# Softmax sums as four 128x32 products per two steps, their reciprocals on 32 partitions, and B's softmax split over GpSimd, ScalarE and VectorE

**Profile.** The page is one execution under the profiler, slowest core; times in us unless marked ns, Lnnn a source line. Parts: engine busy times, 40 slices in busy tenths (PEclk is TensorE's granted clock), DMA queues, the critical chain, the costliest instruction groups (busy, mean ns, idle before and its releaser), DMA issues.

```text
span 613.5 us, 10590 instructions; the slowest of 8 cores (604.1 to 613.5 us)
## 1 busy us (share of the span) xinstructions
PE 483.9 (79%) x3014; PEld 192.7 (31%) x3014; DVE 366.5 (60%) x728; ACT 418.0 (68%) x736; POOL 145.9 (24%) x96
## 2 busy tenths in 40 slices
PE   0108459786979988988988988988988987887994
PEld 0005235343423333333333333333333332332441
DVE  0014747867115766666766666766666766675675
ACT  0030555242378999989999989999999889952432
POOL 4400703433401122122222132122132224220000
PEclk9997788797989999999999999999999999998998
DMA  8997392144711112112313112213116367848785
GB/s 111 185 211 182 102 239 64 44 159 128 138 24 27 27 27 53 27 27 40 56 26 52 28 27 36 44 26 53 27 28 112 66 98 70 112 80 280 273 306 211
DMA packets 72243, 58.69 MB, mean 96 GB/s; under 512 B 54602, under 2 KB 61514, under 8 KB 71420
## 3 DMA queue, kind: packets, MB, share of 16 engines
q1 hardware_dynamic: 63996, 44.29, 28.4%
q0 software_dynamic: 8192, 13.73, 15.3%
HBM read 48.12 MB, written 10.50 MB: 96 GB/s over the span
## 4 chain that ended last, share of the span: by engine, by line
PE 53%; ACT 13%; DVE 12%; DMA 10%; issue 9%; SPq 1%; POOL 0%; DVEq 0%; POOLq 0%; ACTq 0%
PE psum L651 11%; ACT big L810 9%; PE psum L617 8%; PE psum L603 8%; PE psum L703 7%; DMA big<-x 7%; PE psum L619 6%; PE psum L549 4%; DMA big<-big 3%; PE psum L679 2%; DVE big L934 2%; PE psum L585 2%; DVE big L981 2%; DVE big L1035 2%; DVE big L980 1%
## 5 line engine op out<-in xcount | busy, mean ns | idle before, releaser
L810 ACT ACTIVATE big<-psum 128x1024 bf16<-128x1024 f32 x256 | 247.1, 1020 | 8.4 <-PE psum L604 7.3
L451 POOL TENSOR_TENSOR big<-big 128x1536 bf16<-128x1536 f32 (+1 forms) x32 | 84.4, 2638 | 251.3 <-DVE big L1049 251.3
L1035 DVE CUSTOM_DVE_ANT_0 big<-psum,big 128x384 f32<-128x384 f32 (+1 forms) x128 | 75.9, 593 | 77.6 <-PE psum L679 76.6
L603 PE MATMUL psum<-big 64*128 64x512 bf16 x256 | 84.0, 379 | 37.6 <-ACT big L810 35.9
L617 PE MATMUL psum<-big 128*64 128x512 bf16 x256 | 100.2, 391 | 4.8 <-DVE big L981 3.9
L618 PE MATMUL psum<-big 128*64 128x512 bf16 x256 | 100.7, 393 | 0.0
L620 PE MATMUL psum<-big 128*64 128x512 bf16 x256 | 97.6, 381 | 0.0
L619 PE MATMUL psum<-big 128*64 128x512 bf16 x256 | 97.5, 381 | 0.0
L651 PE MATMUL psum<-big 128*128 128x512 bf16 x352 | 91.6, 383 | 0.0
L604 PE MATMUL psum<-big 64*128 64x512 bf16 x256 | 85.3, 385 | 0.0
L824 ACT ACTIVATE big<-big 128x384 f32<-128x384 f32 (+1 forms) x128 | 77.5, 606 | 5.3 <-DVE big L1035 4.7
(11 more groups left out here) (110 smaller groups left out, 668.9 us busy)
## 6 DMA issues: line engine op xcount, KB each, us to landing
big<-x SPq DMA_DIRECT2D x32, 512.0 KB, 6.4
out<-big SPq DMA_DIRECT2D x16, 512.0 KB, 3.6
big<-w_ada POOLq DMA_DIRECT2D x6, 1024.0 KB, 15.9
big<-w_col POOLq DMA_DIRECT2D x13, 256.0 KB, 9.8
big<-big SPq DMA_DIRECT2D x80, 32.0 KB, 2.9
scr<-row SPq DMA_DIRECT2D x1, 2048.0 KB
big<-w_out POOLq DMA_DIRECT2D x8, 256.0 KB, 6.1
big<-scr SPq DMA_DIRECT2D x1, 1536.0 KB, 8.9
```

What stands on the lines that cost most here:

```text
L451: e.tensor_tensor(out=P4[hb][:, :, jsl], in0=s4[hb][:, :, jsl], in1=den[:, i0:i0 + 4].unsqueeze(2).broadcast_to([128, 4, 128 * (c1 - c0)]) ...
L603: e.matmul(bank(sL), QKA[lo, 4, ksl], QKA[lo, hp, qsl], start=True, stop=True)
L810: e.activation(out=PT[i % 4], in_=psum[:, sL:sL + 2, :], func=AF.Exp, scale=0.125).then_inc(s_exp, 1)
L1035: e.tensor_tensor_reduce(out=s4[hb][:, h % 4, jsl], in0=bank(7)[:, 0:128 * (c1 - c0)], in1=BT[:, h, jsl], scale=-0.125, scalar=nsink[:, h: ...
```

**Timings so far.**

- time, median of 3 runs: 614.87 us
- the profiled execution's own time: 615.03 us
- its span, slowest core / fastest core: 613.5 / 604.1 us
- granted TensorE clock, slowest core: 0.960 of full speed
- busy: TensorE / ScalarE / VectorE / GpSimd: 483.9 / 418.0 / 366.5 / 145.9 us
- the same from 300 to 350 us (50 us): 45.80 / 46.73 / 35.15 / 12.35 us

**Reference program.**

```python
h = rms_norm(x, g_pre) * (1 + scale) + shift               # (8, 2048, 1024)
qa, ka, va, ga, qb, kb, vb, gb = split(h @ w_in)           # 8 query heads and 2 kv heads of 64, for A and for B
qa, ka = axial_rope(rms_norm(qa)), axial_rope(rms_norm(ka))
# A: every query against all 2048 keys
oa = softmax(qa @ ka.T * 0.125) @ va * silu(ga)
# B: 128-query blocks against 384 keys, |distance| <= 128
s = where(valid, qb @ kb.T * 0.125 + bias, -1e30)
m = maximum(max(s), sink)
e = exp(s - m)
p = e / (sum(e) + exp(sink - m))
ob = p @ vb * silu(gb)
y = concat([oa, ob]) @ w_out
out = x + gate * rms_norm(y, g_post)
```

**Patch.** It has five parts. (1) A's sums: the ones matrix is cut to 32 columns, and the sums of two iterations and two heads are four products into the four 32-partition quarters of bank 5, so that each head's sum stands in two parts. (2) The sums go from row 0 of each quarter to DRAM, come back over 32 partitions, are added and inverted there, and go through DRAM again, spread over all partitions. (3) The two products of the post step move from VectorE to GpSimd. (4) B's exponential: GpSimd subtracts the maximum of each head, one ScalarE instruction takes the exponential of four heads, and VectorE sums them. (5) GpSimd's norm is four instructions with a scalar per partition in place of one with a broadcast operand. B's softmax runs two to three steps later in the programs.

```diff
--- before.py
+++ after.py
@@ -81,6 +81,8 @@
     row_t = nc.dram_tensor("row", [8, 512], F32, kind="Internal")
     scr_t = nc.dram_tensor("scr", [8, 128, 512], F32, kind="Internal")
     scr_d = scr_t.ap()
+    sum_t = nc.dram_tensor("sums", [4, 512], F32, kind="Internal")
+    rec_t = nc.dram_tensor("recs", [2, 512], F32, kind="Internal")
 
     wada_v = wada_d.rearrange("c p (k n) -> c p k n", k=8)
     wcol_v = wcol_d.rearrange("c p (k n) -> c p k n", k=8)
@@ -200,6 +202,8 @@
         PT = [bf16v(o_A + i * 512, 512).rearrange("p (u q) -> p u q", u=2) for i in range(4)]
         Os = f32v(o_A + 2048, 512)
         Rs = f32v(o_A + 2560, 512)
+        sums = ropec[0:32, 0:64]
+        recs = ropec[0:32, 64:96]
         etmp = [f32v(o_A + 3072 + i * 512, 512) for i in range(2)]
         xg = [f32v(o_X + i * 512, 512) for i in range(2)]
         s4 = [f32v(o_B + i * 1536, 1536).rearrange("p (h j) -> p h j", h=4) for i in range(2)]
@@ -234,6 +238,7 @@
         d_slot = [sem(f"d_slot{i}") for i in range(12)]
         d_wo = [sem(f"d_wo{i}") for i in range(8)]
         d_shuf = [sem(f"d_shuf{i}") for i in range(12)]
+        d_s1, d_s2, d_r1, d_r2 = sem("d_s1"), sem("d_s2"), sem("d_r1"), sem("d_r2")
         d_ptb = [sem(f"d_ptb{i}") for i in range(2)]
         d_xr = [sem(f"d_xr{i}") for i in range(3)]
         d_out = [sem(f"d_out{i}") for i in range(3)]
@@ -249,7 +254,7 @@
         s_g1, s_gr, s_g2, s_gg = sem("s_g1"), sem("s_gr"), sem("s_g2"), sem("s_gg")
         s_bqk, s_ttr, s_bts, s_bex, s_bes = sem("s_bqk"), sem("s_ttr"), sem("s_bts"), sem("s_bex"), sem("s_bes")
         s_bden, s_br, s_bn, s_bpv, s_bo = sem("s_bden"), sem("s_br"), sem("s_bn"), sem("s_bpv"), sem("s_bo")
-        s_bp0 = sem("s_bp0")
+        s_bp0, s_bsh, s_pp = sem("s_bp0"), sem("s_bsh"), sem("s_pp")
         s_y, s_ysq, s_yln, s_yrstd, s_yt, s_yadd = sem("s_y"), sem("s_ysq"), sem("s_yln"), sem("s_yrstd"), sem("s_yt"), sem("s_yadd")
 
 
@@ -351,7 +356,9 @@
             e.dma_start(out=GG[0:1, :], in_=gpost_d).then_inc(d_gpost, 16)
             for n in range(NT):
                 for hb in range(2):
-                    e.wait_ge(s_bn, 2 * n + hb + 1)
+                    if hb == 1:
+                        sp_sums(e, n)
+                    e.wait_ge(s_bn, 4 * (2 * n + hb) + 4)
                     if n == 0:
                         e.wait_ge(s_bp0, hb + 1)
                     if n >= 2:
@@ -369,6 +376,16 @@
                     e.dma_start(out=xr[tb % 3], in_=x_v[tb + 3]).then_inc(d_xr[tb % 3], 16)
             for i in range(3):
                 e.wait_ge(d_out[i], 16 * len(range(i, NT, 3)))
+
+        def sp_sums(e, g):
+            e.wait_ge(s_apc, 2 * g + 1)
+            e.dma_start(out=sum_t.ap(), in_=Rs[0:97:32, :]).then_inc(d_s1, 16)
+            e.wait_ge(d_s1, 16 * (g + 1))
+            e.dma_start(out=sums.rearrange("p (r j) -> p r j", r=4), in_=sum_t.ap().rearrange("r (p j) -> p r j", j=16)).then_inc(d_s2, 16)
+            e.wait_ge(s_ap, 2 * g + 2)
+            e.dma_start(out=rec_t.ap().rearrange("u (p j) -> p u j", j=16), in_=recs.rearrange("p (u j) -> p u j", u=2)).then_inc(d_r1, 16)
+            e.wait_ge(d_r1, 16 * (g + 1))
+            e.dma_start(out=Rs, in_=bass.AP(rec_t, 0, [[512, 2], [0, 64], [1, 512]])).then_inc(d_r2, 16)
 
         def sp_shuffle(e, r, nt):
             tsl = slice(nt * 512, (nt + 1) * 512)
@@ -407,14 +424,22 @@
                 e.dma_start(out=wslot[SLOT_GB[i]], in_=wcol_v[9 + i]).then_inc(d_slot[SLOT_GB[i]], 16)
                 if i < 3:
                     e.dma_start(out=wslot[SLOT_GA[i]], in_=wcol_v[5 + i]).then_inc(d_slot[SLOT_GA[i]], 16)
-            for n in range(NT):
-                for hb in range(2):
-                    pool_b_norm(e, n, hb)
-                    if n >= 13 and n < 15:
-                        for ch in (4 * (n - 13) + 2 * hb, 4 * (n - 13) + 2 * hb + 1):
-                            if ch == 4:
-                                e.wait_ge(s_g2, 2)
-                            e.dma_start(out=woslot[SLOT_WO[ch]], in_=wout_v[:, ch, :]).then_inc(d_wo[ch], 16)
+            for m in range(nM + 3):
+                if m < nM:
+                    pool_b_shift(e, m // 8, m % 8)
+                if m >= 8 and m % 8 == 5:
+                    pool_a_post(e, m // 8 - 1)
+                if m < 6 or m % 4 != 2:
+                    continue
+                n, hb = (m - 6) // 8, (m - 6) // 4 % 2
+                pool_b_norm(e, n, hb)
+                if n >= 13 and n < 15:
+                    for ch in (4 * (n - 13) + 2 * hb, 4 * (n - 13) + 2 * hb + 1):
+                        if ch == 4:
+                            e.wait_ge(s_g2, 2)
+                        e.dma_start(out=woslot[SLOT_WO[ch]], in_=wout_v[:, ch, :]).then_inc(d_wo[ch], 16)
+                if hb == 0:
+                    continue
                 if n == 4:
                     e.wait_ge(s_f, number[("ga", 0, 3)] + 1)
                     e.dma_start(out=wslot[SLOT_GA[3]], in_=wcol_v[8]).then_inc(d_slot[SLOT_GA[3]], 16)
@@ -425,6 +450,7 @@
                     e.wait_ge(s_f, number[("gb", 3, 3)] + 1)
                     e.wait_ge(s_g1, 1)
                     e.dma_start(out=wgate, in_=wada_v[5]).then_inc(d_wgate, 16)
+            pool_a_post(e, 15)
 
         def pool_rope(e, r):
             a, b = t1[r % 2], t2[r % 2]
@@ -448,8 +474,25 @@
                 e.memset(P4[hb][:, :, 0:128], 0.0).then_inc(s_bp0, 1)
             if n >= 1:
                 e.wait_ge(d_ptb[hb], 16 * n)
-            e.tensor_tensor(out=P4[hb][:, :, jsl], in0=s4[hb][:, :, jsl], in1=den[:, i0:i0 + 4].unsqueeze(2).broadcast_to([128, 4, 128 * (c1 - c0)]),
-                            op=ALU.mult).then_inc(s_bn, 1)
+            for h in range(4):
+                e.tensor_scalar(out=P4[hb][:, h, jsl], in0=s4[hb][:, h, jsl], scalar1=den[:, i0 + h:i0 + h + 1], scalar2=1.0,
+                                op0=ALU.mult, op1=ALU.mult).then_inc(s_bn, 1)
+
+        def pool_b_shift(e, n, h):
+            c0, c1 = keys(n)
+            t = s4[h // 4][:, h % 4, 128 * c0:128 * c1]
+            e.wait_ge(s_ttr, 8 * n + h + 1)
+            e.tensor_scalar(out=t, in0=t, scalar1=-1.0, scalar2=nm[:, 8 * n + h:8 * n + h + 1], op0=ALU.mult, op1=ALU.add).then_inc(s_bsh, 1)
+
+        def pool_a_post(e, g):
+            hp, qc = g // 4, g % 4
+            qsl = slice(qc * 512, (qc + 1) * 512)
+            e.wait_ge(d_r2, 16 * (g + 1))
+            e.wait_ge(s_apc, 2 * g + 2)
+            e.wait_ge(s_gt, gate_number[("ga", hp, qc)] + 1)
+            e.tensor_tensor(out=Rs, in0=Rs, in1=GT[:, hp, qsl], op=ALU.mult).then_inc(s_pp, 1)
+            e.wait_ge(s_pp, 2 * g + 1)
+            e.tensor_tensor(out=GT[:, hp, qsl], in0=Os, in1=Rs, op=ALU.mult).then_inc(s_pp, 1)
 
 
         def pe_program(e):
@@ -497,8 +540,7 @@
                     pe_a_qk(e, 2 * m + 2)
                     pe_a_qk(e, 2 * m + 3)
                 pe_b_qk(e, m // 8, m % 8)
-                pe_a_pv(e, 2 * m)
-                pe_a_pv(e, 2 * m + 1)
+                pe_a_pv(e, m)
                 for k, a, b, part in work[m]:
                     if k == "bpv":
                         pe_b_pv(e, a)
@@ -603,21 +645,22 @@
             e.matmul(bank(sL), QKA[lo, 4, ksl], QKA[lo, hp, qsl], start=True, stop=True)
             e.matmul(bank(sU), QKA[hi, 4, ksl], QKA[hi, hp, qsl], start=True, stop=True).then_inc(s_qk, 1)
 
-        def pe_a_pv(e, i):
-            hp, qc, kb = itersA[i]
-            g = i // NT
-            pt = PT[i % 4]
-            st, sp_ = (kb == 0), (kb == NT - 1)
-            if i == 0:
+        def pe_a_pv(e, m):
+            g = 2 * m // NT
+            if m == 0:
                 e.wait_ge(s_rt, n_rt(12))
                 e.wait_ge(s_vev, 8)
-            if kb == 0 and g >= 1:
+            if m % 8 == 0 and g >= 1:
                 e.wait_ge(s_apc, 2 * g)
-            e.wait_ge(s_exp, i + 1)
-            e.matmul(bank(OB1, lo), V[:, kb, 0:64], pt[:, 0, :], start=st, stop=sp_)
-            e.matmul(bank(OB1, hi), V[:, kb, 64:128], pt[:, 1, :], start=st, stop=sp_)
-            e.matmul(bank(OB2, lo), ones_bf, pt[:, 0, :], start=st, stop=sp_)
-            e.matmul(bank(OB2, hi), ones_bf, pt[:, 1, :], start=st, stop=sp_).then_inc(s_pv, 1)
+            for i in (2 * m, 2 * m + 1):
+                kb = i % NT
+                e.wait_ge(s_exp, i + 1)
+                for u, parts in ((0, lo), (1, hi)):
+                    e.matmul(bank(OB1, parts), V[:, kb, 64 * u:64 * u + 64], PT[i % 4][:, u, :], start=(kb == 0), stop=(kb == NT - 1))
+            for k in range(4):
+                mm = e.matmul(bank(OB2, slice(32 * k, 32 * k + 32)), ones_bf[:, 0:32], PT[(2 * m + k % 2) % 4][:, k // 2, :],
+                              start=(m % 8 == 0), stop=(m % 8 == 7))
+            mm.then_inc(s_pv, 1)
 
         def pe_wait_bank6(e, job):
             k = order6[job]
@@ -692,7 +735,7 @@
         def pe_out(e, tb):
             b0 = 0 if tb % 2 == 0 else 2
             if tb % 4 == 0:
```

(81 more changed lines are left out.)

**Effect.** Run time went up by 8.3%.

The changed kernel took 666.39 us, median of 4 runs (665.60 to 667.23), against 614.91 us for the kernel before beside it: a ratio of 1.083, interval 1.080 to 1.086. It is slower by 51 us; 594 us was forecast. The profiled execution has a span of 664.1 us on its slowest core and a granted TensorE clock of 0.908 there.

What follows compares the result with a forecast made beforehand. ScalarE and TensorE, both nearly full, were taken as the bound. A group falls 2.1 us from 24.8 to 22.7 us, 0.8 us is given back, and 16 x 1.3 = 21 us of gain makes 594 us, range 580 to 611.

Steps and rivals of the forecast that it cites:

- The feared rival: GpSimd's norm of B: slow new forms make it 4.9 us, score buffers 2 us late, about 630 us; slower 0.14.
- the likeliest case: GpSimd's norm of B, as four instructions in place of one of 2.75 us, takes perhaps 3.0 us.
- The time of a group: Mid-kernel, a group of eight steps takes about 24.8 us before the change and 22.7 us after, repeated 16 times.
- The allowance for B's score buffer: B's score buffer chain takes 6.8 us where steps leave about 6.6 us; 0.8 us per group given back.
- TensorE's term: Feature steps: four product slots for values and sums become three, 0.21 us each, so 2.65 falls to about 2.45 us.
- ScalarE's term: B's exponentials: four costing 3.3 us become one of about 1.5 us, saving 1.8 us per four steps.
- The good mechanism: Fewer TensorE slots and merged B exponentials gain 1.3 us per group, 16 times, 21 us in all.

**Why the prediction was wrong.**

**The step that failed: the new transfers had no term in the sum.** The prediction priced the engines' instructions and took 594 us from them; the path of the sums and reciprocals by way of DRAM was in the change but not in the sum. Its last transfer decided the outcome. Main cause: that load reads two rows of 2 KB, each 64 times, with an outermost dimension of size 2, and so ran on about two of 16 DMA engines (a tenth busy, some 45 GB/s). The post step could begin only 8.8 us after the issue, and the transpose of B's weights behind it in the same queue landed 8.5 us after its issue at the median, not 3.7 us. GpSimd works in order, so B's norm waited with the post step; VectorE's copies of the finished outputs waited for the post step; TensorE waited for the transposes; and ScalarE, which limits the kernel with TensorE, stood idle 105.3 us for the scores of A in all. With the same bytes in two transfers of outermost dimension 64, and nothing else changed, the kernel took 619.8 us in place of 666.4, and ScalarE's wait fell to 65.7 us; with two transfers of outermost dimension 2 it took 677.9 us. So 46.6 of the 51.5 us lie in this one pattern (45 us by the ratios to the kernel before). The forecast of 594 us, with 611 us as its upper end, would have missed even with the load spread; what follows tells why.

**Part of the loss is the clock.** Stretches of the changed kernel around one such wait (length; busy time of TensorE, its weight loads, VectorE, ScalarE and GpSimd, each with its instructions; then the granted clock as a share of 2.4 GHz, DMA share, GB/s):

```profile
310.00:314.00 4.00, 2.44 (x21) 0.69 (x17) 3.35 (x8) 4.00 (x6) 0.00 (x0) 1.00 0.13 47
314.00:318.20 4.20, 0.00 (x0) 0.00 (x0) 0.09 (x1) 0.54 (x1) 2.60 (x3) 0.74 0.87 76
318.20:320.00 1.80, 1.77 (x8) 0.56 (x10) 1.30 (x3) 0.00 (x0) 1.80 (x4) 0.50 0.00 0
320.00:322.00 2.00, 2.00 (x13) 0.40 (x9) 1.37 (x4) 1.58 (x2) 1.40 (x3) 0.50 0.00 0
322.00:323.50 1.50, 1.50 (x9) 0.37 (x8) 0.45 (x1) 0.36 (x1) 0.88 (x1) 0.72 0.98 189
323.50:326.00 2.50, 2.50 (x18) 0.76 (x17) 0.63 (x2) 1.84 (x3) 0.59 (x1) 1.00 0.28 50
```

TensorE did nothing from 314.0 to 318.2 us, since it waited for the transpose; the clock fell from 2.4 to 1.2 GHz in that time and stood there until about 322.8 us, while TensorE was full again. A product for A's scores took 0.60 us at 319.66 and 0.39 us at 323.61. From 300 to 350 us the mean clock was 0.90, against 1.00 in the kernel before, and 1.00 again with the load spread. How much of the 46.6 us is the wait and how much the slower products behind it was not separated.

**The feared rival did not come.** The prediction's way to a slower kernel was that GpSimd is slow on the new forms, with a norm of 4.9 us. Four new instructions took 2.26 us in a row, less than the 3.0 us taken for the likeliest case and the 2.75 us of the old single one. The direction of that rival came true by another mechanism, which its 630 us did not cover.

**The time of a group was misread.** The prediction began from 24.8 us for the eight steps of a group in the kernel before. The copies at the groups' ends, read over all 16 groups, are 22.9 us apart. Its steps with a feature job, 2.65 us each, are right; the time of the steps around the group's end was too large. Two lines of the chain of the kernel before show how that can come about:

```profile
306.31 0.98 PE psum L651 x4
...
315.20 0.97 PE psum L651 x4
```

The second is the first feature job of a new group, the first the last one of the group before, and 8.9 us lie between. Six steps of 2.65 us and 8.9 us make 24.8 us, but the step that begins at 306.31 us is then counted twice; without it 22.1 us are left. Whether the prediction went this way is not on record. It forecast 22.7 us and 0.8 us on top for the new group, which is above the 22.9 us that the kernel already took: its gain was a gain on a misread start.

**The allowance for B's score buffer was not needed.** The prediction gave 0.8 us a group back, since the buffer of B's scores would come free late. With the load spread VectorE waited 2.7 us for GpSimd's norm in the whole run, four times.

**TensorE's term was half as large.** Three slots in place of four should take 0.2 us off a feature step. The chain with the load spread, from 317.61 us on (pieces of 0.00 us between these lines left out):

```profile
317.61 0.55 PE psum L660 x4
318.17 0.33 PE psum L662 x4
318.50 0.97 PE psum L695 x4
319.47 0.32 PE psum L646
...
319.79 0.21 PE psum L646
...
320.00 0.16 PE psum L723
320.16 0.55 PE psum L660 x4
```

A step is 20.16 - 17.61 = 2.55 us, against 2.65 us before. Four value products (L660) take 0.55 us, and the four narrow sums side by side (L662) 0.33 us: they do run together, but the first product after each change of shape costs 0.33 us and not 0.21 us, and the sums are now a shape of their own. The kernel before had one such change of shape less in a step: 0.33 us for the first of four pairs, and 0.21 us for each of the others. So 0.1 us a step is saved. The Trainium skill, "TensorEngine Tiling (Array Packing)", section "Key Properties", states that a change of the tiling mode drains TensorE. The rows agree with it, at 0.12 us.

**ScalarE's term was too large, and only part of it became time.** The price of the new instruction was right: B's exponential of four heads took 1.48 us over 1536 columns, where 1.5 us was forecast. The price of the old way was not. The prediction added 0.62 us for each exponential and 0.20 us for its accumulator read, 3.3 us for four, and so counted 1.8 us saved, twice a group. But the instructions overlap, so their durations don't add up: in the kernel before, an exponential of 0.62 us began at 318.47 us and its accumulator read at 318.98 us. ScalarE's busy time over the first 11 intervals, the kernel before and then the one with the load spread (columns as above; ScalarE is the fourth of the busy times):

```profile
197.47:450.25 252.78, 226.51 (x1476) 80.46 (x1474) 171.77 (x398) 233.38 (x397) 60.59 (x24) 1.00 0.21 37
...
196.25:437.96 241.71, 214.33 (x1457) 70.36 (x1477) 164.86 (x376) 209.03 (x243) 134.47 (x202) 1.00 0.27 51
```

233.38 - 209.03 us over 11 groups is 2.2 us a group, not 3.6. Of these, 1 us arrived (22.0 us a group against 23.0). The rest became idle time: in the steps with a feature job TensorE sets the length, 2.55 us.

**The good mechanism was given back later.** With the load spread, the first 11 intervals bring 252.8 - 241.7 = 11.1 us, 1.0 us a group, where 1.3 us was forecast. The last four lose 102.6 - 90.8 = 11.8 us, and the stretch behind the last copy takes 3.2 us more. TensorE's granted clock over the last four was 0.88 against 1.00 before; its part in the loss was not separated from that of the waits. The prediction multiplied one group by 16 and so left that out. Two reasons offer themselves. Four more transfers a group pass through the same DMA engines as the loads of gate and output weights late in the kernel: with most of those weights left out the kernel took 609.8 us, and the last four groups 93.6 us. And B's norm stands later in the programs than before, so the transposes have less time; this was not tried apart. B's new softmax alone, without any transfer of the reciprocals, shows the late loss too (27.3 and 24.8 us in groups 13 and 14) and took 613.3 us. The 3.2 us behind the last copy were not tried.

**What to carry to other kernels.**

Take a saving from an engine's busy time in a stretch, not from a sum of durations that overlap. Take a period from its repeats over the whole span, and check that the stretch that is multiplied looks like the others, above all where late loads share the DMA engines.

**What the runs showed of the hardware.**

- A load of 256 KB with an outermost dimension of size 2 was awaited 8.8 us, with about a tenth of the DMA engines busy; as two transfers of outermost dimension 64 each landed in 3.0 us at the median, over the whole run. As two transfers of outermost dimension 2 it was awaited 101.2 us in the run, against 19.7 us.
- A DMA transpose issued behind the narrow load was held up with it: 8.5 us to landing at the median against 3.7 us.
- Four products on 32 columns each ran side by side in 0.33 us, of which 0.12 us came from the change of shape.
- GpSimd took 0.57 to 0.59 us for 384 columns with scalars per partition, 1.5 ns a column (means over the run, with longer ones among them: 0.59 and 0.64 us), and 1.79 ns with a broadcast operand (2.75 us for 1536).
- On ScalarE an exponential of 0.62 us and its accumulator read of 0.20 us overlapped with each other and their neighbours: eight such pairs a group gave way to two exponentials of 1.48 us, and ScalarE's busy time fell by 2.2 us, not 3.6.
